# Attention scores as three passes of split queries and keys, and a later split of one weight block

### What is the reference?

```python
def attend(q, kg, vg, valid):
    logits = jnp.einsum('bqhd,bqkhd->bqhk', q, kg) * (HEAD_DIM ** -0.5)
    logits = jnp.where(valid[:, :, None, :], logits, NEG_INF)
    p = jax.nn.softmax(logits, axis=-1)
    return jnp.einsum('bqhk,bqkhd->bqhd', p, vg)
...
z = jnp.einsum('btd,de->bte', rmsnorm(x, ln), w_in)        # u, q, k, v and the indexer's inputs
h = x + jnp.einsum('bte,ed->btd', concat(pool_out, attn_out), w_out)
a = jnp.square(relu(jnp.einsum('btd,df->btf', rmsnorm(h, ln2), w_ff1)))
y = rmsnorm(h + jnp.einsum('btf,fd->btd', a, w_ff2), ln_f)
```

### What was edited?

New tiles hold the high and low parts of the prompt's q and k. They lie where the normalized input, the split weights and k's neighbours lay. GpSimd makes them, block by block: two blocks before the first unit, then one block at every second step. A score is now three accumulating passes per head, the two heads taking turns. Because the key's high part occupies the space of the split weights, the first output weight block is split when the last scores are done, and no longer before the attention.

```diff
+        q_hi = at("q_hi", A_X + C4 * T * 4, [P, C4, T], R)
+        q_lo = at("q_lo", A_X + XN + C4 * T * 4, [P, C4, T], R)
+        k_hi = at("k_hi", A_W + 2 * KC * P * 4, [P, C4, NP], R)
+        k_lo = at("k_lo", A_K, [P, C4, T], R)
...
-            for n in range(5, N_OUT + 1):
+            for n in range(5, N_OUT):
                 proj_split(n)
...
+            def qk_split(j):
+                cols = slice(P * j, P * j + P)
+                zero_t = zero[:, 0:1].unsqueeze(2).broadcast_to([P, C4, P])
+                nc.gpsimd.tensor_tensor(k_hi[:, :, cols], kT[:, :, cols], zero_t, ALU.add).then_inc(s_qk, 1)
+                pool.wait_ge(s_qk, 4 * j + 1)
+                nc.gpsimd.tensor_tensor(k_lo[:, :, cols], kT[:, :, cols], k_hi[:, :, cols].bitcast(F), ALU.subtract).then_inc(s_qk, 1)
+                nc.gpsimd.tensor_tensor(q_hi[:, :, cols], qT[:, :, cols], zero_t, ALU.add).then_inc(s_qk, 1)
+                pool.wait_ge(s_qk, 4 * j + 3)
+                nc.gpsimd.tensor_tensor(q_lo[:, :, cols], qT[:, :, cols], q_hi[:, :, cols].bitcast(F), ALU.subtract).then_inc(s_qk, 1)
+            for c in range(C4):
+                for g in range(3):
+                    wait_evac(pool, ("proj", N_Q + c, g))
+            qk_split(0)
+            qk_split(1)
...
             def rows_half(q0, q1):
                 for q in range(q0, q1):
+                    if q == 2 * QB - 1:
+                        for u in range(NU - C4, NU):
+                            for e in range(2):
+                                wait_full(pool, ("qk", 2 * u + e, n_half(QB - 1) - 1))
+                        proj_split(N_OUT)
                     spread(q)
                     if q % 2 == 1 and q // 2 + ranked[0] + 1 <= QB:
                         mask_sum(q // 2 + ranked[0] + 1)
+                    if q % 2 == 0 and q // 2 + 2 < QB:
+                        qk_split(q // 2 + 2)
                     if q >= 1:
                         o_low(q - 1)
...
             def qk(u, halves=(0, 1)):
                 j, c = units[u]
+                if c == 0 and halves[0] == 0:
+                    pe.wait_ge(s_qk, 4 * j + 4)
                 for hf in [x for x in halves if x < n_half(j)]:
                     w = min(512, P * (j + 1) - 512 * hf)
-                    for e in range(2):
-                        r0 = DH * e
-                        name = ("qk", 2 * u + e, hf)
-                        ps = begin(pe, name)
-                        mm(ps[:, 0:w], qT[r0:r0 + DH, c, P * j:P * j + P],
-                           kT[r0:r0 + DH, c, 512 * hf:512 * hf + w], True, True).then_inc(fullof(name), 1)
+                    for i, (a, b_) in enumerate(((q_hi, k_hi), (q_hi, k_lo), (q_lo, k_hi))):
+                        for e in range(2):
+                            r = slice(DH * e, DH * e + DH)
+                            name = ("qk", 2 * u + e, hf)
+                            ps = bank[plan[name][0]] if i else begin(pe, name)
+                            last = mm(ps[:, 0:w], a[r, c, P * j:P * j + P], b_[r, c, 512 * hf:512 * hf + w], i == 0, i == 2)
+                            if i == 2:
+                                last.then_inc(fullof(name), 1)
```

More of the change, by code:

```diff
@@ L195, in hymba_pool_dsa_step @@
         assert C4 * NB * HQ + G * SK <= moff[QB] and C4 * NB * HQ + G * (SK + (NPG + 1) * P) <= moff[QB] + T
+        q_hi = at("q_hi", A_X + C4 * T * 4, [P, C4, T], R)
+        q_lo = at("q_lo", A_X + XN + C4 * T * 4, [P, C4, T], R)
+        k_hi = at("k_hi", A_W + 2 * KC * P * 4, [P, C4, NP], R)
+        k_lo = at("k_lo", A_K, [P, C4, T], R)
+        assert C4 * NP <= 4 * KC * P
         acc = at("acc", A_Q, [P, KC, T], F)
@@ L460, in hymba_pool_dsa_step @@
         s_rd = sem("denominator")
+        s_qk = sem("attention_operands_split")
         s_exp_on = sem("exponential_loaded")
```

### Where does the old version spend its time?

The page is one execution under the profiler, slowest core; times in us unless marked ns, Lnnn a source line. Parts: engine busy times, 40 slices in busy tenths (PEclk is TensorE's granted clock), DMA queues, the critical chain, the costliest instruction groups (busy, mean ns, idle before and its releaser), DMA issues.

```text
span 1352.3 us, 25244 instructions
## 1 busy us (share of the span) xinstructions
PE 1309.8 (97%) x9720; PEld 1212.9 (90%) x9720; DVE 696.0 (51%) x1611; ACT 534.1 (39%) x1075; POOL 584.0 (43%) x607
## 2 busy tenths in 40 slices
PE   5989999999999999999999999999999999999998
PEld 4957999995666899878999999999999999999997
DVE  5368997777985222227934434434544333333445
ACT  5345787747776322325533334334300110111034
POOL 5432975441331311321277667667433333333610
PEclk9999999999999999999999999999999999999999
DMA  6340113310001775782233323323531332133203
GB/s 195 74 104 17 46 42 112 94 50 1 1 12 37 265 231 192 237 281 95 80 112 126 111 81 127 111 80 127 192 112 47 111 112 93 66 112 111 63 1 128
DMA packets 143550, 141.68 MB, mean 105 GB/s; under 512 B 21081, under 2 KB 111321, under 8 KB 143424
## 3 DMA queue, kind: packets, MB, share of 16 engines
q1 hardware_dynamic: 124933, 116.31, 27.0%
q10 hardware_dynamic: 17842, 21.94, 4.5%
q0 software_dynamic: 656, 1.84, 0.6%
HBM read 111.87 MB, written 26.50 MB: 102 GB/s over the span
## 4 chain that ended last, share of the span: by engine, by line
PE 81%; DVE 6%; ACT 2%; issue 1%; POOL 0%; ACTq 0%; DVEq 0%; POOLq 0%
PE bank L2096 74%; PE bank L2272 2%; PE bank L2338 2%; DVE junk L1669 1%; ACT sjunk L1119 1%; PE bank L2417 1%; DVE prob L1762 1%; PE bank L2141 1%; DVE lack L1673 1%; PE bank L2605 0%; DVE hid_lo L2021 0%; DVE sqacc L1884 0%; DVE hn_lo L1897 0%; PE bank L2298 0%; DVE cum L1728 0%
## 5 line engine op out<-in xcount | busy, mean ns | idle before, releaser
L2096 PE MATMUL bank<-hid_hi,w_hi 128*128 128x384 f32 (+1 forms) x672 | 217.6, 324 | 0.0
L2096 PE MATMUL bank<-hid_lo,w_hi 128*128 128x384 f32 (+1 forms) x672 | 216.0, 324 | 0.8 <-DVE hid_lo L2021 0.8
L2096 PE MATMUL bank<-hid_hi,w_lo 128*128 128x384 f32 (+1 forms) x672 | 216.2, 322 | 0.0
L2053 DVE TENSOR_TENSOR acc<-bank,acc 128x384 f32<-128x384 f32 x168 | 87.6, 523 | 199.3 <-PE bank L2096 199.3
L690 POOL TENSOR_TENSOR w_hi<-w_raw,zero 128x256 fp32r<-128x256 f32 x108 | 68.7, 636 | 206.1 <-PE bank L2096 190.7
L2096 PE MATMUL bank<-xn_hi,w_hi 128*128 128x384 f32 (+1 forms) x456 | 151.3, 332 | 2.5 <-POOL w_lo L692 1.7
L904 POOL TENSOR_TENSOR w_hi<-w_raw,zero 128x1024 fp32r<-128x1024 f32 x29 | 54.9, 1894 | 221.3 <-PE bank L2096 203.3
L2096 PE MATMUL bank<-xn_lo,w_hi 128*128 128x384 f32 (+1 forms) x456 | 148.1, 325 | 0.0
L2096 PE MATMUL bank<-xn_hi,w_lo 128*128 128x384 f32 (+1 forms) x456 | 147.5, 323 | 0.0
L1416 ACT ACTIVATE hid_hi<-hraw 128x1056 fp32r<-128x1056 f32 x32 | 32.7, 1078 | 257.1 <-DMA hraw<-hidden_dram 130.2
L2096 PE MATMUL bank<-hi_T,hn_hi 128*128 128x264 f32 x448 | 127.5, 285 | 0.0
(11 more groups left out here) (300 smaller groups left out, 3212.0 us busy)
## 6 DMA issues: line engine op xcount, KB each, us to landing
w_raw<-in_w_ff_dram SPq DMA_DIRECT2D x50, 512.0 KB, 3.5
hraw<-hidden_dram SPq DMA_DIRECT2D x16, 1056.0 KB, 7.3
page<-in_cache_k_dram SPq DMA_DIRECT2D x64, 256.0 KB, 3.5
page<-in_cache_v_dram SPq DMA_DIRECT2D x64, 256.0 KB, 3.6
hidden_dram<-stg ACTq DMA_DIRECT2D x56, 264.0 KB, 2.0
w_raw<-in_w_in_dram SPq DMA_DIRECT2D x18, 512.0 KB, 3.7
wr<-in_w_ff_dram SPq DMA_DIRECT2D x14, 512.0 KB, 4.5
xrow<-in_x_prompt_dram SPq DMA_DIRECT2D x8, 512.0 KB, 8.2
```

The source lines that it names most:

```text
L2053: nc.vector.tensor_tensor(v, ps[:, 0:w], v, ALU.add).then_inc(freeof(("dn", gi, m, g)), 1)
L2096: return nc.tensor.matmul(out, lhsT, rhs, start=start, stop=stop)
```

### What were the times without the change?

| what | value |
|---|---|
| profiled execution | 1354.13 us, span 1352.3 us |
| TensorE busy, whole span | 1309.8 us (97%) |
| VectorE, ScalarE, GpSimd busy | 51%, 39%, 43% |
| stretch 314 to 448 us: TensorE, VectorE, ScalarE, GpSimd busy | 128.84, 104.06, 99.46, 35.21 us |
| last copy of projected queries | starts at 309.28 us, takes 0.41 us |
| granted clock in this stretch | 1.00 |

### What happened to the run time?

The edit hardly moved the run time (+0.34%).

The changed kernel takes 1357.29 us (median) and the kernel before, timed beside it, 1352.49 us. The ratio is 1.0034 with a 95% interval of 1.0024 to 1.0043, so the change costs about 4.8 us. One of its nine executions took 3238.03 us and is left out of the ratio. The time lies inside the range that was given (1344 to 1360), but the forecast was a gain of about 2 us. The profiled execution of the changed kernel took 1359.11 us, with a span of 1357.3.

What follows compares the result with a forecast made beforehand. In the prompt attention VectorE and TensorE were taken as full early, TensorE alone as binding late. Passes save 4.4 us, minus 1.5 for the later start and 1 for GpSimd's effects: about 2 us gained, 1351.5 us, range 1344 to 1360.

Steps and rivals of the forecast that it cites:

- about 5 us per block, 40 us in all, mostly in its idle time: Prompt attention: GpSimd's splits of q and k, four operations of 512 elements per block, priced from 0.74 us per 256-element one.
- VectorE slowed beside it: Early attention blocks, GpSimd some 80% busy: VectorE slowed beside GpSimd, or late reciprocals or masks, may cost 1 us.
- late reciprocals: Early attention blocks: reciprocals or masks coming late from a GpSimd some 80% busy, within the same 1 us of possible cost.
- The passes: Score products, last three blocks: three rounded passes take about 0.85 us per wide pair instead of 1.06; about 4.4 us saved.
- change of shape: Wide score pair on TensorE: some 0.15 us added to the three passes' 0.69 us, giving about 0.85.
- The later first score: Attention start: the first split waits for the last q columns, moving the first score from 314.08 to 315 or 316; 1.5 us lost.
- The output weight's split: End of attention: GpSimd's split of the output weight, about 5.5 us, fits into its wait before the last reciprocals.
- The named way to the other side: Score passes: two heads do not overlap with rounded operands; wide pair 1.4 us, kernel about 1360 us; slower overall given 0.25.

### Why was the prediction wrong?

The main cause of the slowdown: the split operations on GpSimd and the ranking operations on VectorE that read two operands from SBUF (a scan, and a multiply with a mask) shut each other out. The one that comes later waits until the other has ended, and its wait shows as a longer duration. With the splits alone, scores as before, the kernel took 1359.86 us, 7.4 more than the kernel before. With the same splits and VectorE's two-operand ranking replaced by one-operand compares, the splits cost 2.1 us (1357.36 against 1355.28 without them). With memory fills in place of the splits, as long but reading nothing, the kernel took 1354.77 us.

**The step that failed: "about 5 us per block, 40 us in all, mostly in its idle time", at a cost of 1 us.** The work was sized almost right: undisturbed the eight blocks' splits take 16 x 1.04 + 16 x 1.27 = 37 us. What failed is the idea that GpSimd's idle time is free. VectorE ranked masks in that time, in a stretch where it was busy for 23.16 of 24 us (336 to 360). In the changed kernel the splits took 47.6 us (single ones 2.63 and 2.76 us), and the six scans went from 11.8 to 13.4 us.

The prediction did name the danger, "VectorE slowed beside it", but gave it no mechanism and shared 1 us between it and late reciprocals. In place of 1 us, and 1.5 more for a later start, the splits cost 6.6 us in the trace of the attention; TensorE's clock was at half for 3.4 us of that trace, and at most 1.7 us of the 6.6 can be its loss by that. They cost that much because both engines lie on one ring early in the attention: GpSimd spreads the reciprocals that TensorE needs to normalize (a small copy, here called a spread) and sums the masks; that feeds VectorE's masks and reciprocals, which feed the next spread. With four splits in the ring, GpSimd was busy for 21.14 of these 24 us, the ring's turns (from a spread to the next but one) went from 8.2, 10.2 and 11.7 us to 10.0, 11.8 and 12.7, and TensorE waited 3.5 us for spreads.

The trace of the kernel before already held the sign. The 0.74 us from which the splits were priced is one subtraction of GpSimd on a weight block. The subtraction before it, of the same shape, took 0.94 us, and it started while VectorE ran the ranking's multiply:

```profile
298.48 0.79 DVE L1733 SCALAR_TENSOR_TENSOR cum<-cum,need,eq 128x384 f32<-128x384 f32 x1
...
298.93 0.94 POOL L692 TENSOR_TENSOR w_lo<-w_raw,w_hi 128x256 fp32r<-128x256 f32 x1
```

The Trainium skill, page SBUF — State Buffer, section "SBUF: two separate sides", has this rule: the ports that VectorE and GpSimd share are an exclusive lock, held for a whole instruction; a VectorE operation meets it in a two-port performance mode, or with two SBUF inputs, the latter only against a GpSimd operation that reads SBUF. The traces here agree on two inputs, in both directions, and on the exception for fills (scan 3.10 instead of 2.01 us; subtraction 2.63 instead of 1.28; fills beside a scan unchanged). No run here tells which mode an operation ran in, though one compare with a single input was shut out too (1.51 instead of 0.62 us beside a split). The prediction did not draw on this rule; one look at what VectorE does in GpSimd's idle time would have raised the price.

**The passes: right in kind, too large in size.** The forecast was about 0.85 us for a pair of score products of 512 columns (two heads) instead of 1.06, both heads side by side; it measured 0.89. The 0.15 us in it for a change of shape had no row behind it; what the pair took beyond three times 0.23 us is 0.2. The gain summed to 4.4 us in the last three blocks. With the passes alone, on operands that need no split, it was 2.7 us in the trace of the whole attention. A pair of 512 gave 0.17 us instead of 0.2, and a pair of 384 took 0.72 instead of 0.84; the rest of the shortfall was not traced.

**The later first score: mis-sized, in the safe direction.** Forecast 1.5 us, measured 0.76, of which 0.2 was there before the attention began.

**The output weight's split: right so far as shown.** It was forecast to fit into GpSimd's wait ahead of the last reciprocals, and it ran there, from 440.5 to 446.0 us, with 2.4 us of idle time behind it. Moving it back, on top of the passes alone, gave 1350.91 instead of 1351.71 us, with overlapping intervals.

**The named way to the other side: wrong.** It was that the two heads of a pass do not overlap, at 1360 us. They overlap; the time came near it by another way. That the measured time lies inside the range of 16 us is owed to its width.

The sum that would have held, in the attention: -2.7 from the passes and +6.6 from the splits, 3.9 us; the trace of the change has 4.0, and the median of the kernel moved by 4.8. Forecast were -4.4 and +2.5. So of the 5.8 us between the two sums 4.1 are the splits and 1.7 the passes.

**The rival that fell.** That the splits hurt through their place in GpSimd's queue was tested by cutting each block's splits in halves, k's at one step and q's at the next, behind the mask sum. VectorE's waits for masks went from 2.4 us to none, and the kernel took 1356.65 us, 0.6 less than with whole splits. The queue's order is a small part of it.

**What stays open.** The passes alone have a median of 1351.71 us, only 0.75 below the kernel before, though their trace shows 2.7. A good part of this is the granted clock: at each mean clock that executions of both kernels show, the passes alone are shorter by 1.5 to 3.9 us, on one or two executions each, and on top of the splits the passes gain 2.6 us in the medians (1357.29 against 1359.86). But the mean clock was 0.995 in the median with the passes alone and 0.998 in the kernel before. In one profiled execution, of the passes with the weight split early, the clock was at 1.2 GHz for 10.2 us early in the attention, and 2.5 us went there. How often the clock falls in each kernel, and what decides it, was not settled.

### What carries over to other kernels?

Before work is moved into an engine's idle time, look up what the engine beside it does in just that time: GpSimd operations that read SBUF are not free beside VectorE operations with two SBUF operands (nor, here, beside one compare with a single operand), and both sides pay. In a profile this shows as one operation with two durations (1.28 and 2.63 us for one shape), not as idle time, so compare the shortest and the longest of a group before trusting its mean. An off-path engine that feeds a full one back in a ring has only the slack of the ring, not all its idle time.

### What did the runs show of the hardware?

- The exclusion spares VectorE operations with one operand in PSUM and one in SBUF: the masked logits of 512 took 677 ns with and without the splits, and the accumulation of 128x256 outputs 420 and 419 ns. VectorE's one-operand compares with a sum left the splits at 1.04 and 1.27 us. It does not spare every operation with one operand: a compare without a sum, f32 to bf16, took 1.51 us instead of 0.62 behind a split that reads.
- GpSimd's memset beside a scan of 768 left it at 1.75 us and kept its own mean of 1.16 us. A GpSimd subtraction behind it, which reads, was held by a ranking multiply (1.54 instead of 0.73 us).
- TensorE's granted clock fell to half (1.2 GHz) for about 3 to 10 us early in the attention in 4 of 9 profiled executions, of different kernels, and it had returned by 336 us (by 346 in the kernel with the splits alone). In the kernel with the splits alone it fell just after a wait of 1.40 us for a spread. In the passes with the weight split early it fell at 319.5 us with no wait over 0.31 us in the 4 us ahead; the passes alone have the same waits, and there it did not fall. With the splits in halves a wait of 1.43 us was followed by no fall. In the changed kernel it fell just after a wait of 1.36 us for a spread; TensorE's timeline there:

```profile
330.30 0.44 PE L2333 MATMUL bank<-ident,rdenb 128*128 128x128 f32 x2 [1.36 <-POOL rdenb L859]
```

The busy times of the five engines in the 5 us that follow, and then the granted clock, 0.66 on the mean though TensorE was busy for 4.70 us:

```profile
330.00:335.00 5.00, 4.70 (x32) 3.32 (x32) 3.90 (x17) 3.04 (x12) 4.01 (x6) 0.66 0.00 0
```
